# Mixing beside an input product, attention in another order, and filler matmuls at joints

**Profiler page.** How to read it: one execution, slowest core, us unless ns; L and a number is a source line. 1 busy time by engine, 2 the same in 40 slices (tenths; PEclk the granted TensorE clock), 3 DMA queues, 4 the chain that set the end, 5 groups by cost and what they waited for, 6 DMA issues and landing times.

```text
span 2447.1 us, 37238 instructions
## 1 busy us (share of the span) xinstructions
PE 2137.4 (87%) x13494; PEld 1779.9 (73%) x13494; DVE 1531.2 (63%) x2782; ACT 945.1 (39%) x1700; POOL 785.9 (32%) x740
## 2 busy tenths in 40 slices
PE   7999999999999998899996999897876868777878
PEld 6998978899889895799986999886842323222323
DVE  4555646774775567577457564645676666666664
ACT  4444455343434435444445554544421121212111
POOL 0000000820560074083000000001267777777774
PEclk9999999999999998899997999998988989998999
DMA  5555514665465463365532456532599999999997
GB/s 180 173 171 167 210 68 145 212 203 176 156 214 181 144 203 108 104 206 198 170 122 94 148 187 190 174 113 69 181 361 409 409 409 409 409 410 409 409 409 307
DMA packets 154327, 551.77 MB, mean 225 GB/s; under 512 B 17488, under 2 KB 19920, under 8 KB 153184
## 3 DMA queue, kind: packets, MB, share of 16 engines
q0 software_dynamic: 80640, 293.64, 30.9%
q1 hardware_dynamic: 70512, 244.87, 30.6%
q10 hardware_dynamic: 3056, 11.72, 1.3%
HBM read 549.11 MB, written 1.05 MB: 225 GB/s over the span
## 4 chain that ended last, share of the span: by engine, by line
PE 64%; DMA 14%; DVE 10%; issue 5%; POOL 4%; ACT 2%; DVEq 0%; ACTq 0%; POOLq 0%
PE psum L442 17%; PE psum L444 17%; PE psum L443 17%; PE psum L1986 6%; DMA space<-in_peer_u,idxs 4%; DMA dab<-in_peer_u,idxs 3%; PE psum L507 3%; DMA raw<-in_peer_v,idxs 2%; DMA freed<-in_peer_v,idxs 2%; DVE wl L399 1%; POOL freed L2622 1%; DVE hidl L1577 1%; POOL space L2607 1%; DVE sq L2299 1%; ACT wh L393 1%
## 5 line engine op out<-in xcount | busy, mean ns | idle before, releaser
L399 DVE TENSOR_TENSOR wl<-raw,wh 128x1024 fp32r<-128x1024 f32 (+1 forms) x475 | 626.1, 1324 | 539.4 <-ACT wh L393 537.6
L442 PE MATMUL psum<-xh,wh 128*128 128x272 f32 (+1 forms) x2760 | 815.4, 295 | 100.8 <-DVE xl L1502 55.7
L444 PE MATMUL psum<-xh,wl 128*128 128x272 f32 (+1 forms) x2760 | 805.7, 292 | 0.0
L443 PE MATMUL psum<-xl,wh 128*128 128x272 f32 (+1 forms) x2760 | 803.9, 291 | 0.0
L393 ACT ACTIVATE wh<-raw 128x1024 fp32r<-128x1024 f32 (+1 forms) x475 | 485.4, 1035 | 409.6 <-PE psum L444 397.9
L442 PEld LDWEIGHTS psum<-xh,wh 128*128 128x128 f32 x2760 | 535.7, 194 | 114.0 <-issue 76.7
L443 PEld LDWEIGHTS psum<-xl,wh 128*128 128x128 f32 x2760 | 536.0, 194 | 0.2
L444 PEld LDWEIGHTS psum<-xh,wl 128*128 128x128 f32 x2760 | 535.6, 194 | 0.0
L1986 PE MATMUL psum<-freed,space 128*128 128x512 f32 x564 | 275.1, 633 | 89.3 <-ACT space L1825 58.7
L1986 PEld LDWEIGHTS psum<-freed,space 128*128 128x128 f32 x564 | 108.5, 201 | 253.3 <-issue 178.7
L443 PE MATMUL psum<-hidl,wh 128*128 128x272 f32 (+1 forms) x960 | 275.6, 287 | 0.0
(11 more groups left out here) (331 smaller groups left out, 2303.4 us busy)
## 6 DMA issues: line engine op xcount, KB each, us to landing
raw<-in_gu SPq DMA_DIRECT2D x176, 512.0 KB, 4.2
raw<-in_dn SPq DMA_DIRECT2D x96, 512.0 KB, 4.2
space<-in_ada POOLq DMA_DIRECT2D x48, 512.0 KB, 4.9
raw<-in_up SPq DMA_DIRECT2D x32, 512.0 KB, 3.7
raw<-in_in SPq DMA_DIRECT2D x30, 512.0 KB, 3.7
raw<-in_dn SPq DMA_DIRECT2D x32, 384.0 KB, 3.2
raw<-in_na_qkv SPq DMA_DIRECT2D x24, 512.0 KB, 3.7
raw<-in_da_qkv SPq DMA_DIRECT2D x24, 512.0 KB, 4.3
```

The source lines that it names most:

```text
L399: v.tensor_tensor(wl[:, n % SLOTS, 0:width], raw[:, n % SLOTS, 0:width], wh[:, n % SLOTS, 0:width].bitcast(F32), ALU.subtract).then_inc(sp ...
L442: pe.matmul(dst, wh[:, s, w_], xh_, start=first, stop=False)
L443: pe.matmul(dst, wh[:, s, w_], xl_, start=False, stop=False)
L444: mm = pe.matmul(dst, wl[:, s, w_], xh_, start=False, stop=last)
```

**Old kernel.**

| | before |
|---|---|
| time, median of 3 runs | 2452.38 us |
| time of the profiled execution, its span | 2448.77 us, 2447.1 us |
| TensorE matmuls busy | 2137.4 us (87%) |
| VectorE busy | 1531.2 us (63%) |
| ScalarE busy | 945.1 us (39%) |
| GpSimd busy | 785.9 us (32%) |
| mean granted TensorE clock | 0.951 |
| chain that ended last | PE 64%, DMA 14%, DVE 10%, issue 5%, POOL 4%, ACT 2% |

**Reference program.**

```python
def second_block(...):
    z = rms_norm(h, norm_mix_g)
    proj = z @ w_in                                # "in2": 1024 x 1536
    u_pool, u_lru, u_gate = proj[:, :512], proj[:, 512:1024], proj[:, 1024:]
    # windows 2, 4, 8, 16: mean of the window minus the value, then a 128 x 128 matmul per group
    y_pool = multiscale_pool_mixer(u_pool, pool_w, pool_b, pool_scale)
    xb = causal_depthwise_conv(u_lru, conv_w, conv_b)          # 4 taps
    r, i = sigmoid(xb @ gate_a + b), sigmoid(xb @ gate_x + b)  # blocks of 64
    a = exp(8 * r * log_sigmoid(lru_L))
    y_lru = scan(a, sqrt(1 - a * a) * i * xb) * gelu(u_gate)
    h = h + concat(y_pool, y_lru) @ w_out          # "out2"
    h = h + square(relu(rms_norm(h, g) @ w_up)) @ w_down       # "up2", "dn2"
    h = h + sigmoid(rms_norm(h, g2) @ w_gate + b) * (p @ w_proj)   # "gate2", "proj2"
    return rms_norm(h, norm_final_g)

def third_block(...):
    h = rms_norm(x, norm1_g) * (1 + sc1) + sh1
    b_gate, c_gate, hc, q, k, v = split(h @ w_in)  # "in3", "v3"
    y_conv = b_gate * conv3(c_gate * hc)           # 3 taps
    y_attn = window_attention(norm(q), norm(k), v, rel_bias, sinks)  # 8 heads of 64
    mixed = concat(group_norm(y_conv), group_norm(y_attn))
    x = x + g1 * (mixed @ w_out)                   # "out3"
    h2 = rms_norm(x, norm2_g) * (1 + sc2) + sh2
    return x + g2 * peer_ffn(h2)                   # "wq3", then 128 gathered rows per token and table
```

**Modification.** New filler matmuls (`pe_spin`) of 128 columns, whose result nobody reads, are issued after the norm sums at eleven joints: 18 of them at six joints of the first block (behind each of its four feed-forward halves and behind the two attention outputs "o0" and "o1") and ahead of "v3" and of "wq3"; 12 ahead of "up2" and of "gate2"; 10 between the two norms ahead of "v3". In the second block VectorE computes the convolution and the pooling sums in between the evacuations of "in2", TensorE runs the pooling and gate matmuls before "proj2", and VectorE forms the low parts of the first units of "out2" later. In the third block two of four convolution tiles move behind the logits of steps 1 and 2, the last values matmuls go ahead of the convolution's spread, and VectorE scales the attention's output before the convolution's. The other places of `pe_spin` look like the one shown after "o0".

```diff
+    def pe_spin(pe, n):
+
+        for _ in range(n):
+            pe.matmul(bank[7][:, 0:P], ones[:], ident[:], start=True, stop=True)
...
@@ -1170,13 +1176,11 @@
             turned(n)
             if n:
                 values(n - 1)
-            if n == N - 2:
-                pe.wait_ge(wa_logits, N)
-                group_sums(pe, bank[0], 4, 6)
-            if n == N - 1:
-                pe.wait_ge(conv_inverse, 1)
-                group_spread(pe, 0, 4, lambda t: bank[1 + t // 2][:, t % 2 * SEQ:(t % 2 + 1) * SEQ])
+        pe.wait_ge(wa_logits, N)
+        group_sums(pe, bank[0], 4, 6)
         values(N - 1)
+        pe.wait_ge(conv_inverse, 1)
+        group_spread(pe, 0, 4, lambda t: bank[1 + t // 2][:, t % 2 * SEQ:(t % 2 + 1) * SEQ])
         pe.wait_ge(wa_copied, N)
...
@@ -1237,22 +1241,39 @@
             if n == 1:
                 sinks_out(0)
                 for c in range(4):
-                    act.wait_ge(mix_in, 17 + c)
+                    act.wait_ge(mix_in, 13 + c)
                     act.activation(sq[:, (6 + c) % 8, 0:SEQ], br[:, 4 + c, 0:SEQ], ACT.Square).then_inc(gsq, 1)
         sinks_out(1)
         act.wait_ge(gss, 2)
         act.activation(cinv, bank[0][0:16, 0:SEQ], ACT.Sqrt, bias=eps[0:16, :], scale=1.0 / 64).then_inc(grms, 1)
         squares(0)
         squares(1)
+        act.wait_ge(wa_sums, 1)
+        act.activation(wa_stat(4), wa_stat(4), ACT.Sqrt).then_inc(wa_root, 1)
         for c in range(4):
             act.wait_ge(g_done, 6 + c + 1)
             act.activation(xh[:, c, 0:SEQ], br[:, 4 + c, 0:SEQ], ACT.Copy).then_inc(xh_ready, 1)
-        act.wait_ge(wa_sums, 1)
-        act.activation(wa_stat(4), wa_stat(4), ACT.Sqrt).then_inc(wa_root, 1)
         act.wait_ge(wa_back, 1)
         for c in range(4):
             act.activation(xh[:, 4 + c, 0:SEQ], wa_back_bank(c), ACT.Copy,
                            scale=col("attn_out_g_3", c)).then_inc(xh_ready, 1)
+
+    def dve_conv3(v, c):
...
@@ -1272,6 +1293,8 @@
             logits(n)
             if n == 1:
                 sink_terms(0)
+            if n in (1, 2):
+                dve_conv3(v, n + 1)
         sink_terms(1)
         v.wait_ge(grms, 2)
         v.reciprocal(cinv, cinv).then_inc(conv_inverse, 1)
@@ -1283,17 +1306,9 @@
         for i in range(2):
             v.wait_ge(wa_squared, i + 1)
             did(v.tensor_reduce(wa_stat(3, 8 * i, 8), wa_sq[i].rearrange("p (h d) -> p h d", d=64), AX, ALU.add))
-            if i == 0:
-                for c in range(4):
-                    v.wait_ge(g_spread, 3 + c // 2 + 1)
-                    v.scalar_tensor_tensor(out=br[:, 4 + c, 0:SEQ], in0=br[:, 4 + c, 0:SEQ],
-                                           scalar=col("conv_out_g_3", c),
-                                           in1=bank[1 + c // 2][:, c % 2 * SEQ:(c % 2 + 1) * SEQ], op0=ALU.mult,
-                                           op1=ALU.mult).then_inc(g_done, 1)
         settle(v)
         v.scalar_tensor_tensor(out=den, in0=wa_stat(3), scalar=1.0 / 64, in1=den, op0=ALU.mult,
                                op1=ALU.add).then_inc(wa_sums, 1)
-        dve_rest(v, lambda c: br[:, 4 + c, 0:SEQ], SEQ, 4)
         v.wait_ge(wa_root, 1)
...
+        for c in range(4):
+            v.wait_ge(g_spread, 3 + c // 2 + 1)
+            v.scalar_tensor_tensor(out=br[:, 4 + c, 0:SEQ], in0=br[:, 4 + c, 0:SEQ], scalar=col("conv_out_g_3", c),
+                                   in1=bank[1 + c // 2][:, c % 2 * SEQ:(c % 2 + 1) * SEQ], op0=ALU.mult,
+                                   op1=ALU.mult).then_inc(g_done, 1)
+        dve_rest(v, lambda c: br[:, 4 + c, 0:SEQ], SEQ, 4)
...
@@ -1696,35 +1717,34 @@
         act_ffn(act, 1, 1)
 
         act_lead(act, lambda c: col("norm_mix_g_2", c), SEQ, on_h(act))
-        walk(act, L["in2"], act_split, root_first(act, SEQ))
+        def lru_terms(b, i, nb):
+            if b == 2:
+                adid(act.activation(lru[:, 0, :], col("lru_L_2", 0, 4), ACT.Abs))
+                asettle(act)
+                act.activation(lru[:, 1, :], lru[:, 0, :], ACT.Exp, scale=-1.0).then_inc(lru_a, 1)
+        walk(act, L["in2"], act_split, root_first(act, SEQ, lru_terms))
         act.wait_ge(late_in, 16 * 5)
         x = L["in2"]
         act.wait_ge(unit_done, x.u0 + x.units)
         act_leading(act, lambda c: pT[:, c, :], lambda c: None, SEQ, 2)
-
-        act.activation(lru[:, 0, :], col("lru_L_2", 0, 4), ACT.Abs).then_inc(act_step, 1)
-        step["act"] += 1
-        asettle(act)
-        act.activation(lru[:, 1, :], lru[:, 0, :], ACT.Exp, scale=-1.0).then_inc(lru_a, 1)
-        walk(act, L["proj2"], act_split)
-        for g in range(2):
-            for c in range(4):
-                act.wait_ge(mix_out, 4 * g + c + 1)
-                act.activation(w2[:, 12 + 4 * g + c, :], bank[4 * g + c][:, 0:SEQ], ACT.Sigmoid,
+        act.wait_ge(evac_done, x.e0 + 12)
+        for c in range(4):
+            act.activation(w2[:, 8 + c, :], w2[:, 8 + c, :], ACT.Gelu_apprx_tanh).then_inc(lru_a, 1)
+        for c in range(4):
+            act.wait_ge(mix_out, 4 + c + 1)
+            for g in range(2):
+                act.activation(w2[:, 12 + 4 * g + c, :], bank[4 + c][:, g * SEQ:(g + 1) * SEQ], ACT.Sigmoid,
                                bias=col("gate_a_b_2" if g == 0 else "gate_x_b_2", c)).then_inc(lru_a, 1)
-        act.wait_ge(lru_a, 9)
+        act.wait_ge(lru_a, 13)
         act.wait_ge(lru_v, 1)
         for c in range(4):
             act.activation(w2[:, 20 + c, :], w2[:, 12 + c, :], ACT.Exp, scale=lru[:, 6, c:c + 1]).then_inc(lru_a, 1)
             act.activation(w2[:, 24 + c, :], w2[:, 12 + c, :], ACT.Tanh, scale=lru[:, 7, c:c + 1]).then_inc(lru_a, 1)
-        x = L["in2"]
-        act.wait_ge(evac_done, x.e0 + 12)
-        for c in range(4):
-            act.activation(w2[:, 8 + c, :], w2[:, 8 + c, :], ACT.Gelu_apprx_tanh).then_inc(lru_a, 1)
+        walk(act, L["proj2"], act_split)
         for c in range(4):
             act.wait_ge(lru_v, 2 + c)
             act.activation(w2[:, 24 + c, :], w2[:, 24 + c, :], ACT.Sqrt).then_inc(lru_a, 1)
-        act_leading(act, lambda c: sq[:, c, 0:SEQ], lambda c: act.wait_ge(mix_in, 9 + c), SEQ)
+        act_leading(act, lambda c: sq[:, c, 0:SEQ], lambda c: act.wait_ge(mix_in, 5 + c), SEQ)
...
         product(pe, L["o0"], xn(T1), na_ready)
         seq_pe["xn"] += 5
         pe_norm(pe, T1)
+        pe_spin(pe, 18)
...
         product(pe, L["in2"], xn(SEQ), pe_xn(pe), after_block=sums_after(SEQ, ada=True))
         seq_pe["xn"] += DC
+        pe.wait_ge(late_in, 16 * 5)
+        pe.wait_ge(evac_done, L["proj2"].e0)
+        for g in range(4):
+            pe.wait_ge(pooled, g + 1)
+            pe.matmul(bank[g][:, 0:SEQ], poolw[:, g, :], w2[:, 4 + g, :], start=True, stop=True).then_inc(mix_out, 1)
+        for c in range(4):
+            pe.wait_ge(mix_in, c + 1)
+            for g in range(2):
+                mm = pe.matmul(bank[4 + c][:, g * SEQ:(g + 1) * SEQ], gatew[:, g, c, :], w2[:, c, :], start=True,
+                               stop=True)
+            mm.then_inc(mix_out, 1)
+        pe.wait_ge(mix_in, 8)
         product(pe, L["proj2"], xn(SEQ), pe_xn(pe))
         seq_pe["xn"] += 2
-        pe.wait_ge(evac_done, L["out2"].e0)
-        for g in range(2):
-            for c in range(4):
-                pe.wait_ge(mix_in, c + 1)
-                pe.matmul(bank[4 * g + c][:, 0:SEQ], gatew[:, g, c, :], w2[:, c, :], start=True,
-                          stop=True).then_inc(mix_out, 1)
-        for g in range(4):
-            pe.wait_ge(mix_in, 4 + g + 1)
-            pe.wait_ge(lru_a, 2 + g)
-            pe.matmul(bank[g][:, 0:SEQ], poolw[:, g, :], w2[:, 4 + g, :], start=True, stop=True).then_inc(mix_out, 1)
         product(pe, L["out2"], xn(SEQ), pe_xn(pe))
         seq_pe["xn"] += DC
+        pe_spin(pe, 12)
         product(pe, L["up2"], xn(SEQ), pe_xn(pe), after_block=sums_after(SEQ))
         seq_pe["xn"] += DC
         seq_pe["hid"] += F2C
         product(pe, L["dn2"], lambda k: (hid2[0][:, k, :], hid2[1][:, k, :]), pe_hid(pe, F2C))
+        pe_spin(pe, 12)
         product(pe, L["gate2"], xn(SEQ), pe_xn(pe), taken=gate_scaled, taken0=L["gate2"].a0,
                 after_block=sums_after(SEQ))
         seq_pe["xn"] += DC
 
         pe_norm(pe, SEQ)
+        pe_spin(pe, 10)
         pe_norm(pe, SEQ)
+        pe_spin(pe, 18)
         x = L["v3"]
...
+        def pool_sums(n):
+            s = 1 << n
+            lo = 2 * s - 1
+            src = sums[:, (n + 1) % 2] if n else att
+            dst = sums[:, n % 2]
+            settle(v)
+            did(v.tensor_tensor(dst[:, n:4, lo:T1], src[:, n:4, lo:T1], src[:, n:4, lo - s:T1 - s], ALU.add))
+            settle(v)
+            did(v.tensor_tensor(w2[:, 4 + n, :], dst[:, n, META:T1], invc[:, n, :], ALU.mult))
+            settle(v)
+            v.tensor_tensor(w2[:, 4 + n, :], w2[:, 4 + n, :], att[:, n, META:T1], ALU.subtract).then_inc(pooled, 1)
+
```

(66 more changed lines are left out.)

**After the run.** Faster: a run takes 1.2% less time than it did.

The changed kernel takes 2421.45 us, the median of 4 runs (2419.99 to 2427.95), against 2451.78 us before: a ratio of 0.9879, 95% interval 0.9857 to 0.9901. The profiled execution took 2419.99 us, with a span of 2418.3 us against 2447.1 us before.

The account below looks back on a forecast made before the run. The prediction took TensorE to bound all that the change touches. Fillers 20 us, second block 7 us and attention 5 us sum to 32 us off about 2452 us: 2420 us, range 2402 to 2438 us.

Parts of the forecast that it names:

- the fillers: Ten joints with a TensorE wait, clock kept at 2.4 GHz: 10 times 2.0 us gives 20 us.
- the second block: Pooling and convolution move beside "in2", so "out2" starts 8 us sooner, less 1 us: 7 us.
- the attention: Third block: logits some 2.9 us sooner, final transposes freed; "out3" about 6 us sooner, less 1 us: 5 us.
- the reordering: Moved work in the second and third blocks, 7 us and 5 us: 12 us together.
- TensorE bounds all that the change touches: Weight products run back to back, gathers start after "wq3", so time won on TensorE should reach the end.
- the clock is at half for 4.2 us: Joint into "in2": after a 5.00 us wait, matmuls run about 4.2 us at half rate, losing 2.1 us.
- The fillers' length: 18 fillers of 128 columns take 3.8 us, inside the wait; from eight 272-column norm matmuls in 3.60 us.
- its allowance: Second block: 1 us taken off the 8 us for a VectorE that is then full beside "in2".
- The head start of 2.9 us: Third block's attention: the logits start some 2.9 us sooner.
- The way to the other side: Clock falls before fillers; they take 7.6 us in 5.0 us waits, eleven joints lose 2.6 us each: 2469 us; slower: 0.05.

**Why the prediction was right, and which of its terms were not.**

The prediction said 2420 us, in a range of 2402 to 2438 us, by a sum of 20 us for the fillers, 7 us for the second block and 5 us for the attention. Measured were 2421.45 us. The total is right, but all three terms were off, and to opposite sides: the fillers brought less than their term, the attention and the second block more. That the total came within 2 us is luck in part. The two parts of the reordering were never timed apart; their terms are judged by profiles.

**The main cause** of the gain is the reordering and the fillers in about equal parts: the reordering alone brought the kernel from 2451.62 to 2437.13 us, the fillers alone to 2437.70 us. The reordering was put at 12 us and brought 14.5 us; the fillers were put at 20 us and brought 13.9 us alone and 15.7 us on top of the reordering. With fillers at the five late joints only, on top of the reordering, the kernel took 2418.58 us, 18.6 us less than with none. Each of these times is known to about 6 us, so 14 to 19 us is all that they say of the fillers.

**"TensorE bounds all that the change touches" was the step that failed.** It is not so at the six joints of the first block, where a product waits for the norm ahead of it; the fillers were put at 2 us for each. There VectorE adds the residual and forms the next product's low parts, one set every 1.18 us, and the first 48 matmuls of the product take 8.15 us, with part of them at half the rate as well as with none. From norm to norm the first joint took 16.99 us before at a mean granted clock of 0.90 and 16.99 us after at 1.00. All six joints together took 102.35 us before, 102.88 us with the reordering alone and 101.71 us after: the six groups brought 0.6 to 1.2 us in place of 12 us. With these six groups taken out the kernel took 2418.58 us, no more than with them; with twice as many fillers there each joint grew by only 0.57 to 0.75 us, though the product began 2.8 us later in it. The step from "the clock is at half for 4.2 us" to "2.1 us are lost" holds only where TensorE's next work does not wait for somebody else. It was read from a joint of this very kind, the one into the second block's input product "in2", whose stretch from norm to norm was 16.75 us before at a mean clock of 0.80 and 16.77 us after at 1.00.

**Where TensorE does set the pace, the fillers paid nearly what was said, except at one joint.** The five late joints lie ahead of the second block's products "up2" and "gate2", between the two norms ahead of the third block's "v3", ahead of "v3" itself and ahead of "wq3". The stretch with "up2" became 1.9 us shorter with the fillers alone and 2.65 us shorter on top of the reordering, that with "gate2" 1.5 us, the one between the two norms ahead of "v3" 1.3 us, and from the norm ahead of "wq3" to the end it was 0.9 to 1.4 us: 5.6 to 6.9 us that repeat. The 18 fillers ahead of "v3" brought 0.1 us in the changed kernel: the clock fell after them, from 1583.1 to 1586.5 us, while the product waited 0.31 to 0.37 us for each of its first portions. At the other ten joints it stayed at 2.4 GHz. The fillers' length was slightly under-sized: 18 take 4.18 us (36 records) where 3.8 us were predicted, from a norm of 3.60 us in 15 records, of which there are 16 in 3.83 us. They ended 0.98 to 1.44 us before TensorE's next work.

**The rest of the fillers' 14 to 16 us lies in stretches without fillers**, and its size was not foreseen; that it came near what the first block's joints failed to bring is luck. The same kernel, the reordering without fillers, had its third-block attention take 31.82 us in one execution and 26.03 us in another, at mean clocks of 0.67 and 0.87. The stretch into the attention varied by 2 us (74.97 and 76.99 us in these two executions), and a feed-forward stretch of the first block by 2.9 us (201.46 and 204.34 us), this one at a clock of 1.00 in both: its additional waits are for VectorE. With all eleven groups, the six early ones twice as long, the stretch from the norm beside "in2" to the first matmul of the second block's output product "out2" took 66.52 us, more than the 65.13 and 64.98 us without any filler. So single profiles say little about several microseconds of this, and what part of the timed 14 to 16 us the fillers cause there is not shown. The Trainium skill, "TensorE: Matmul & The Clock Gate", section "What's actually happening", says that the half rate is the default state which activity releases, and, of a kernel's start, that the same kernel can see a different number of slow matmuls from run to run; the 0.67 and 0.87 of the two executions above, far behind the start, are a difference of that kind. They were on different chips, and both lengths of the attention occurred on each.

**The second block was under-sized by its allowance.** The pooling and the convolution moved beside the input product "in2", and what remains between its end and the output product "out2" was put at some 28 us; it is 28.81 us, from 37.88 us. Of the 9.1 us the prediction took 8 and then took off 1 us for a VectorE too full beside the input product. That cost was not there: "in2" takes 34.66 us from its norm to its end, 34.65 us before, with VectorE busy for 28.30 us of it in place of 17.80 us. With the reordering alone the stretch from the norm beside "in2" to "out2" gained 7.4 us in place of 9.06 us, since the gate and pooling matmuls behind "in2" ran partly at the half rate in that execution (4.17 and 3.14 us for 3.62 and 1.97 us).

**The attention was under-sized.** Predicted were 6 us less 1 us of new waits; the profile after shows 9.40 us. The head start of 2.9 us came as said (2.94 us). From the first logits to the root of the convolution's norm it is 1.61 us less. The norm sums that moved behind the last transposes account for most of it, since ScalarE's last copies no longer wait for them; 0.31 us are the clock's (from the first transposes to the fourth group of values matmuls 8.92 us before and 8.61 us after). The tail gave 4.85 us: VectorE scales the attention's output at once, and the convolution's spread runs beside that. Here too the clock has a share that no run separates: the spread and the last values matmuls took 2.90 and 1.97 us before, partly or wholly at half the rate, and 1.99 and 1.10 us after. With the clock at half for most of it (a mean of 0.67), as in one execution of the reordering alone, the same order gained only 3.54 us (31.82 for 35.36 us); the size depends on that as much as on the order.

**The way to the other side did not come.** It was that the clock falls before the fillers run, so that they take 7.6 us, outlast the wait and make the kernel take 2469 us; they took 4.18 us, at the full rate, inside the wait.

**What to carry to other kernels.**

Before pricing a slow clock, look at what the first matmuls behind the wait are fed by: if another engine delivers their operands more slowly than TensorE would consume them at the full clock, a fallen clock costs little or nothing (here 0.6 to 1.2 us over six joints), and fillers bring as little. Compare the stretch from one fixed event to the next at two clocks, not the rate of single matmuls. When a gain lies in the clock, profile the same kernel twice before reading a cause into a difference of a few microseconds, and time each half of a combined change alone: here a total within 2 us of the forecast hid 12 us that were expected at six joints and of which about 1 us came, and a gain of several microseconds in stretches that the forecast had not priced.

**What the runs showed of the hardware that was not expected.**

- The granted clock of a stretch can differ between executions of one kernel: 0.67 and 0.87 in the attention, 5.79 us apart, on two chips; with kernels of the same order that have fillers counted in, each chip gave both lengths. TensorE was busy for 25.60 and 19.63 us there; the other engines did their work in nearly the same time (VectorE 17.16 us in both, ScalarE 18.81 and 18.54 us).
- The fillers of 128 columns on 32-bit floats, 18 of them in 4.18 us, hold the clock at the full rate through a wait of 5 us, and 36 of them in 8.20 us do so as well. It can still fall behind them: at "v3" it fell while the product started in small portions with waits of 0.31 to 0.37 us between them, and its matmuls went at half the rate from 1583.1 to 1586.5 us.
- ScalarE's table loads took 1.28 us each in the mixing. The Trainium skill, "ScalarE: Activation LUTs", section "What ACT_TABLE_LOAD costs", has the same figure for the load and counts a drain of about 1.38 us on top of it for every switch. Here no such drain shows, and the measurement decides: in the changed kernel a load from 1289.19 us is followed by its first activation at 1290.49 us, and the next load starts at 1291.84 us, 0.02 us after that activation has ended.
